# Gate blocks of the merge on one 512-column and one 256-column matmul, with the halves added on VectorE

### What is the reference?

```python
gates = sigmoid(x @ w_in[:, last 4 * 2048 columns])        # (tokens, 4, 2048)
merged = sum(gates[:, i] * (y[i] @ w_branch[i]) for i in range(4))   # y[i]: (tokens, 1024)
x = layer_norm(alpha * x + merged @ w_out)
```

### Which lines change?

The 64 gate blocks of the merge call product_wide. For each of them ScalarE copies the right half of the bank to the gate's place in SBUF; VectorE adds the left half of the bank to it, in place, and releases the bank; ScalarE takes the sigmoid, in place, one block later. The branch blocks are as before. The other lines of the diff put several semaphores of the branches onto shared ones that count (branch_hi, branch_done, branch_gated in place of c_hi, d_hi, ...); no wait changes its meaning by it.

```diff
@@ TensorE
             def merging(b, i, g):
                 j = i % 6
                 if j < 4:
-                    product(pe, b, xhi, xlo)
+                    product_wide(pe, b)
                     return
-                pe.wait_ge(sem("a_done"), 1)
+                pe.wait_ge(sem("branch_done"), branch("done", "a"))
@@ VectorE
             def merging(b, i, g):
                 lo_only(b, i, g)
                 j, m = i % 6, i // 6
                 if j < 4:
+                    dve.wait_ge(sem("gate_part"), g * 8 + (4 * m + j + 1))
+                    nc.vector.tensor_tensor(gates[m][:, j, :], bank(b.bank)[:, 0:T], gates[m][:, j, :], ALU.add
+                                            ).then_inc(evacuated[b.bank], 1)
                     return
@@ ScalarE
                     if j == 0:
 
                         act.wait_ge(sem("gates_free"), 2 * g + m + 1)
-                    nc.scalar.activation(gates[m][:, j, :], bank(b.bank)[:, 0:T], ACT.Sigmoid
-                                         ).then_inc(evacuated[b.bank], 1)
+                    nc.scalar.copy(gates[m][:, j, :], bank(b.bank)[:, T:2 * T]).then_inc(sem("gate_part"), 1)
+                if 0 < j < 5:
+                    last = Block(b.n0 - 1, b.q)
+                    act.wait_ge(evacuated[last.bank], last.uses())
+                    nc.scalar.activation(gates[m][:, j - 1, :], gates[m][:, j - 1, :], ACT.Sigmoid)
                 elif j == 5:
                     col = 2 * g + m
```

More of the change, by code:

```diff
@@ L66, with branch @@
                "squared": ["d", "b", "s0", "s1"], "scaled": ["s0", "s1"], "hi": ["s0", "s1"], "lo": ["s0", "s1"]}
+BRANCHES = {"hi": "cdbaf", "done": "cdbaf", "gated": "dba"}
+def branch(step, name):
+    return BRANCHES[step].index(name) + 1
 def turn(step, name):
@@ L670, in _ @@
                            ).then_inc(sem("bias_ready"), 16)
-            pool.wait_ge(sem("c_done"), 1)
+            pool.wait_ge(sem("branch_done"), branch("done", "c"))
             nc.gpsimd.memset(ain[:, :, 0:PAD], 0.0).then_inc(sem("ain_padded"), 1)
-            pool.wait_ge(sem("d_done"), 1)
+            pool.wait_ge(sem("branch_done"), branch("done", "d"))
             pool.dma_start(sguw[:, :, :].rearrange("p h n -> p (h n)"), sgu_wt).then_inc(sem("sguw_loaded"), 16)
@@ L682, in _ @@
                                     ).then_inc(sem("sguw_masked"), 1)
-            pool.wait_ge(sem("b_done"), 1)
+            pool.wait_ge(sem("branch_done"), branch("done", "b"))
             pool.dma_start(cnt[:, :, :].rearrange("p g n -> p (g n)"), inv_cnt.partition_broadcast(128)
@@ L906, in _ @@
             head_row(1)
-            pe.wait_ge(sem("f_done"), 1)
+            pe.wait_ge(sem("branch_done"), branch("done", "f"))
             for h in range(HEADS):
@@ L1059, in _ @@
             attend_dve(dve, st, "c", cprob, csmall, co, cgate, True, beside_c)
-            dve.wait_ge(sem("c_hi"), 1)
+            dve.wait_ge(sem("branch_hi"), branch("hi", "c"))
             nc.vector.tensor_tensor(ylo[YC][:, :, :], co[:, :, :], yhi[YC][:, :, :].bitcast(f32),
-                                    ALU.subtract).then_inc(sem("c_done"), 1)
+                                    ALU.subtract).then_inc(sem("branch_done"), 1)
             tapped = sem("tapped")
@@ L1106, in _ @@
             dve.wait_ge(sem("norm_out"), turn("out", "d"))
-            nc.vector.tensor_tensor(dacc[:, :, :], dacc[:, :, :], dgate[:, :, :], ALU.mult).then_inc(sem("d_gated"), 1)
+            nc.vector.tensor_tensor(dacc[:, :, :], dacc[:, :, :], dgate[:, :, :], ALU.mult).then_inc(sem("branch_gated"), 1)
             norm_centre(dve, st, "b", bv, WC, stat[0])
             beside_a(4, 5)
-            dve.wait_ge(sem("d_hi"), 1)
+            dve.wait_ge(sem("branch_hi"), branch("hi", "d"))
             nc.vector.tensor_tensor(ylo[YD][:, :, :], dacc[:, :, :], yhi[YD][:, :, :].bitcast(f32),
-                                    ALU.subtract).then_inc(sem("d_done"), 1)
+                                    ALU.subtract).then_inc(sem("branch_done"), 1)
             beside_a(5, 6)
@@ L1134, in _ @@
                 last = nc.vector.tensor_tensor(bug[:, 2 * r:2 * r + 2, :], bug[:, 2 * r:2 * r + 2, :], t, ALU.mult)
-            last.then_inc(sem("b_gated"), 1)
+            last.then_inc(sem("branch_gated"), 1)
             beside_a(9, 10)
-            dve.wait_ge(sem("b_hi"), 1)
+            dve.wait_ge(sem("branch_hi"), branch("hi", "b"))
             nc.vector.tensor_tensor(ylo[YB][:, :, :], bug[:, :, :], yhi[YB][:, :, :].bitcast(f32),
-                                    ALU.subtract).then_inc(sem("b_done"), 1)
+                                    ALU.subtract).then_inc(sem("branch_done"), 1)
             beside_a(10, 11)
@@ L1170, in _ @@
             dve.sem_inc(evacuated[b.bank], 1)
-            dve.sem_inc(sem("a_gated"), 1)
-            dve.wait_ge(sem("a_hi"), 1)
+            dve.sem_inc(sem("branch_gated"), 1)
+            dve.wait_ge(sem("branch_hi"), branch("hi", "a"))
             nc.vector.tensor_tensor(ylo[YA][:, :, :], win_a[:, :, 0:T], yhi[YA][:, :, :].bitcast(f32),
-                                    ALU.subtract).then_inc(sem("a_done"), 1)
+                                    ALU.subtract).then_inc(sem("branch_done"), 1)
             def merging(b, i, g):
@@ L1347, in _ @@
                 nc.vector.tensor_copy(cb[:, g, :], bank(6 + g)[:, 0:384]).then_inc(sem("cb_copied"), 1)
-            dve.wait_ge(sem("f_hi"), 1)
+            dve.wait_ge(sem("branch_hi"), branch("hi", "f"))
             nc.vector.tensor_tensor(mlo[:, 8:16, :], fo[:, :, :], mhi[:, 8:16, :].bitcast(f32),
-                                    ALU.subtract).then_inc(sem("f_done"), 1)
+                                    ALU.subtract).then_inc(sem("branch_done"), 1)
             def group_norm(g, part):
@@ L1639, in _ @@
             act.wait_ge(sem("att_o"), HEADS)
-            nc.scalar.copy(yhi[YC][:, :, :], co[:, :, :]).then_inc(sem("c_hi"), 1)
-            act.wait_ge(sem("c_done"), 1)
+            nc.scalar.copy(yhi[YC][:, :, :], co[:, :, :]).then_inc(sem("branch_hi"), 1)
+            act.wait_ge(sem("branch_done"), branch("done", "c"))
             run("d_gate", to(dgate, ACT.Silu))
@@ L1661, in _ @@
             beside_a(3, 4)
-            act.wait_ge(sem("d_gated"), 1)
-            nc.scalar.copy(yhi[YD][:, :, :], dacc[:, :, :]).then_inc(sem("d_hi"), 1)
+            act.wait_ge(sem("branch_gated"), branch("gated", "d"))
+            nc.scalar.copy(yhi[YD][:, :, :], dacc[:, :, :]).then_inc(sem("branch_hi"), 1)
             norm_square(act, "b", bv, bsq)
@@ L1669, in _ @@
             beside_a(7, 9)
-            act.wait_ge(sem("b_gated"), 1)
-            nc.scalar.copy(yhi[YB][:, :, :], bug[:, :, :]).then_inc(sem("b_hi"), 1)
+            act.wait_ge(sem("branch_gated"), branch("gated", "b"))
+            nc.scalar.copy(yhi[YB][:, :, :], bug[:, :, :]).then_inc(sem("branch_hi"), 1)
             beside_a(9, 12)
@@ L1677, in _ @@
                 split_hi(act, Block(FIRST["a_pool"] + SPLIT))
-            act.wait_ge(sem("a_gated"), 1)
+            act.wait_ge(sem("branch_gated"), branch("gated", "a"))
             act.wait_ge(mm_done, FIRST["a_pool"] + 1)
-            nc.scalar.copy(yhi[YA][:, :, :], win_a[:, :, 0:T]).then_inc(sem("a_hi"), 1)
+            nc.scalar.copy(yhi[YA][:, :, :], win_a[:, :, 0:T]).then_inc(sem("branch_hi"), 1)
             def merging(b, i, g):
@@ L1761, in _ @@
             act.wait_ge(sem("att_o"), 2 * HEADS)
-            nc.scalar.copy(mhi[:, 8:16, :], fo[:, :, :]).then_inc(sem("f_hi"), 1)
+            nc.scalar.copy(mhi[:, 8:16, :], fo[:, :, :]).then_inc(sem("branch_hi"), 1)
             beside_ssd(1, 2)
```

### What does the profiler show before the change?

One profiled execution on the slowest core, in us unless ns is written; L12 is line 12 of the kernel. 1 busy time (PEld: TensorE's weight loads), 2 busy tenths in 40 slices (PEclk: granted clock), 3 DMA queues, 4 the chain that ended last, 5 costly groups with the idle time before them and its releaser, 6 DMA issues.

```text
span 3370.2 us, 54302 instructions
## 1 busy us (share of the span) xinstructions
PE 3250.3 (96%) x21910; PEld 3015.2 (89%) x21910; DVE 2073.6 (62%) x3174; ACT 1511.7 (45%) x2095; POOL 31.1 (1%) x44
## 2 busy tenths in 40 slices
PE   7999998999999997999989999999999999999998
PEld 7999988999999997999879888888888888888886
DVE  3458967545455446455754588766666566666666
ACT  4454444444444334434434544454444444444444
POOL 0000000000000000000000000000000000000000
PEclk9999999999999998999999999999999999999999
DMA  9334534455555542433344466656666766666663
GB/s 278 142 133 175 187 125 168 176 187 178 183 185 178 191 157 100 175 113 125 114 150 146 166 210 211 211 191 226 232 233 236 290 242 239 247 239 247 239 223 133
DMA packets 108258, 638.77 MB, mean 190 GB/s; under 512 B 11616, under 2 KB 28160, under 8 KB 38960
## 3 DMA queue, kind: packets, MB, share of 16 engines
q1 hardware_dynamic: 100368, 591.44, 49.5%
q0 software_dynamic: 7472, 44.57, 3.8%
q10 hardware_dynamic: 240, 0.25, 0.0%
HBM read 597.42 MB, written 38.80 MB: 189 GB/s over the span
## 4 chain that ended last, share of the span: by engine, by line
PE 91%; DVE 6%; ACT 2%; DMA 1%; issue 1%; DVEq 0%; ACTq 0%; SPq 0%
PE bank L376 14%; PE bank L359 14%; PE bank L361 14%; PE bank L360 14%; PE bank L377 7%; PE bank L1010 7%; PE bank L1009 7%; PE bank L1008 7%; PE bank L977 2%; DVE wlo L344 1%; PE bank L503 1%; DMA raw<-stream 1%; ACT whi L338 1%; PE bank L500 1%; DVE dacc L1078 1%
## 5 line engine op out<-in xcount | busy, mean ns | idle before, releaser
L344 DVE TENSOR_TENSOR wlo<-raw,whi 128x1024 fp32r<-128x1024 f32 x1056 | 1289.0, 1225 | 1191.7 <-ACT whi L338 1190.5
L338 ACT CAST whi<-raw 128x1024 fp32r<-128x1024 f32 x1056 | 1104.8, 1049 | 1308.7 <-PE bank L361 783.9
L359 PE MATMUL bank<-xboth,whi 128*128 128x256 f32 x3312 | 947.9, 286 | 43.4 <-DVE xboth L1239 24.1
L360 PE MATMUL bank<-xboth,whi 128*128 128x256 f32 x3312 | 941.7, 284 | 0.0
L361 PE MATMUL bank<-xboth,wlo 128*128 128x256 f32 x3312 | 941.7, 284 | 0.0
L376 PE MATMUL bank<-xboth,whi 128*128 128x512 f32 x2048 | 727.0, 399 | 0.0
L359 PEld LDWEIGHTS bank<-xboth,whi 128*128 128x128 f32 x3312 | 640.8, 193 | 46.3 <-issue 40.0
L360 PEld LDWEIGHTS bank<-xboth,whi 128*128 128x128 f32 x3312 | 640.8, 193 | 0.3
L361 PEld LDWEIGHTS bank<-xboth,wlo 128*128 128x128 f32 x3312 | 640.2, 193 | 0.0
L377 PE MATMUL bank<-xboth,wlo 128*128 128x256 f32 x2048 | 573.1, 280 | 0.0
L376 PEld LDWEIGHTS bank<-xboth,whi 128*128 128x128 f32 x2048 | 384.7, 188 | 89.7
(11 more groups left out here) (348 smaller groups left out, 2970.0 us busy)
## 6 DMA issues: line engine op xcount, KB each, us to landing
raw<-stream SPq DMA_DIRECT2D x528, 1024.0 KB, 4.8
up_activations<-ust SPq DMA_DIRECT2D x128, 128.0 KB, 5.1
gate_matrix<-gstage POOLq DMA_DIRECT2D x8, 2048.0 KB, 14.3
gslice<-gate_matrix POOLq DMA_DIRECT2D x8, 2048.0 KB, 10.7
uin<-up_activations SPq DMA_DIRECT2D x32, 512.0 KB, 5.6
relative_band<-cband POOLq DMA_DIRECT2D x1, 3072.0 KB, 36.6
xraw<-xt SPq DMA_DIRECT2D x1, 2048.0 KB, 7.9
cbias<-relative_band POOLq DMA_DIRECT2D x1, 2048.0 KB, 21.5
```

Source lines behind the costliest of these rows:

```text
L338: nc.scalar.copy(whi[b.half][:, k, :], raw[b.raw][:, k, :]).then_inc(hi_done, 1)
L344: nc.vector.tensor_tensor(wlo[b.half][:, k, :], raw[b.raw][:, k, :], whi[b.half][:, k, :].bitcast(f32), ALU.subtract).then_inc(lo_done, 1)
L359: nc.tensor.matmul(o, whi[b.half][:, k, :], rhi[:, r, :], start=i == 0, stop=False)
L360: nc.tensor.matmul(o, whi[b.half][:, k, :], rlo[:, r, :], start=False, stop=False)
```

### How fast was the old version?

| what | value |
|---|---|
| median of three runs | 3373.84 us |
| time of the profiled execution | 3371.92 us |
| its span in the trace | 3370.2 us |
| TensorE matmul, busy | 3250.3 us (96%) |
| VectorE, busy | 2073.6 us (62%) |
| ScalarE, busy | 1511.7 us (45%) |
| share of TensorE in the chain that ended last | 91% |
| gate sigmoids: number, start of first and of last | 64, 602.3 us, 1132.5 us |

### Faster or slower?

The edit hardly moved the run time (-0.2%).

The changed kernel takes 3367.26 us, the median of 17 runs (3364.83 to 3368.62); the kernel before, in 17 runs beside them, takes 3373.86 us. The ratio is 0.998, with a 95% interval from 0.9973 to 0.9987: 6.6 us or 0.2% faster.

The account below looks back on a forecast made before the run. TensorE was taken to bound the merge: 0.0065 us saved a tile, over 16 tiles and 62 gate blocks, gives 6.5 us (0.19%), with the added copies and additions off its path. Forecast 3367.3 us, range 3363 to 3371.5.

Parts of the forecast that it names:

- the two likeliest outcomes: Whole kernel: within 0.2% of the time before, chance 0.55, and faster, chance 0.40.
- TensorE sets the time of the merge: Merge: TensorE busy for 539.36 of 540 us at full granted clock, VectorE for 276 us, ScalarE for 240 us.
- Both forms push 768 columns a tile, and only the small cost of one matmul goes away: Gate blocks on TensorE: 0.360 us a tile narrow, 0.3535 wide as read off the up blocks, a gain of 0.0065 us.
- 62 of the 64 gate blocks count: Start of the merge: two gate blocks run ahead while TensorE waits for split weights, so 6.5 us gained, not 6.7.
- 23 us of copies more on ScalarE and 27 us of additions on VectorE cost nothing: Gate blocks: a 0.365 us copy and a 0.42 us addition each, off TensorE's path in half idle engines.
- the forecast's way to a slower kernel: Merge: VectorE splits weights later, TensorE waits 0.2 us a block, 12.8 us lost, about 3380 us; chance of slower 0.05.

### Why was the prediction right?

Forecast were 3367.3 us and, at 0.55, a result within 0.2% of the time before; measured were 3367.26 us and a ratio of 0.998 (0.9973 to 0.9987). The gain was 0.196%, and its interval reaches to both sides of 0.2%, so the runs do not decide between the two likeliest outcomes. That the two times agree to 0.04 us is luck: the interval alone is some 2.4 us wide to either side, and two small misses partly cancelled: a tile gained 0.0069 us where 0.0065 was forecast, and 0.4 us of that went into a longer wait at the start of the merge. The main cause of the 6.6 us is that TensorE, which sets the time of the whole merge, needs 0.3531 us for a weight tile in the wide form and 0.3600 in the narrow one. With three matmuls put back in the gate blocks, and everything else of the change kept, the kernel took 3373.39 us against 3373.45 before: the whole gain was gone.

- *TensorE sets the time of the merge.* Right: it is busy for 470.0 of 470 us between 650 and 1120 us, before and after.
- *Both forms push 768 columns a tile, and only the small cost of one matmul goes away; 9.90 us for 28 pairs of the up blocks (those of the second transformer block, which had the wide form already) give 0.3535 us.* Right in kind. The merge's own pairs average 0.3531, so the saving was 0.0069 us a tile and not 0.0065. That it is so small has two parts. Among its like a matmul takes its columns at 2.4 GHz and 0.0133 us more, at 256 columns (0.1200 us, in the merge of the kernel before) as at 512 (0.2267 us, in the down blocks at the end of the kernel), at a granted clock of 1.00 in both. By these figures, an estimate, one matmul fewer would be worth 0.0133 us a tile; but a wide and a narrow matmul in turn take 0.0064 us more than each among its like, and half of the worth is lost again. The price read from pairs held both parts; one worked out from either size alone would have missed. That the up blocks could stand for the merge was luck in one part: their pairs cost 0.3533 us where they run alone, as in the rows read, but 0.3490 in the part in which small fp32 matmuls are put between them. Rows taken from there would have forecast some 11 us.
- *62 of the 64 gate blocks count, since the first two run ahead of a wait.* Nearly right. 64 x 16 x 0.0069 = 7.1 us; TensorE's one wait for split weights at the start of the merge grew from 0.8 us to 1.2, and the stage became 6.7 us shorter.
- *23 us of copies more on ScalarE and 27 us of additions on VectorE cost nothing.* Right: they were busy for 24.5 and 25.6 us more between 600 and 1140 us, and with the copy and the addition left out the kernel took 3366.88 us, and the merge 517.6 us either way. TensorE never waited for the split weights of a later block, so the forecast's way to a slower kernel, 0.2 us lost in each of 64 blocks, did not open.
- *The time after the merge doesn't change.* This was taken for granted, and holds to 0.1 us in 2197.

The Trainium skill, page "TensorE: Matmul & The Clock Gate", section "Wait — 56ns, not 53.3ns?", gives a matmul at the full clock its columns over 2.4 GHz and about 2.5 ns more. By that figure, an estimate, one matmul less on each of 1024 tiles would be worth 2.6 us. The measurement decides and differs: 256 columns take 0.1200 us here, 13 ns above their 0.1067 us at 2.4 GHz, and the stage gained 6.7 us.

What stays open is why a pair in turn costs 0.0064 us more than 0.2267 + 0.1200. Laying the high and the low part of x side by side, so that the wide matmul reads one run of 512 columns, changed nothing (3367.0 us), putting the eight wide matmuls of half a block first and the eight narrow ones behind them gave back 0.0039 us a tile in the merge (3359.62 us in all). So the order is a part of it; whatever keeps wide matmuls of the merge at 0.2306 us, where those of the down blocks take 0.2267, was not found. Nor do the runs tell how much of the price is the matmul's and how much that of the weight load that comes with each.

### What carries over to other kernels?

To join two matmuls that share their weights into one wide one saves no columns, only what one matmul costs beside them, here 7 ns of 360; it pays only where TensorE never rests and the engines that must add the halves do. Take the price from the distance between the starts of neighbours in the same mix of sizes, over a long stretch, and compare two stages by a landmark on either side of each, since two executions of the same code can differ by 2 us elsewhere. Matmuls that accumulate into one bank can be put in another order behind the first one, which has start set, and runs of one size were cheaper here than sizes in turn: with them the kernel took 3359.62 us and not 3367.26.

### What did the runs show of the hardware?

- In the merge of the kernel before, where all matmuls are narrow, the distance between them is 0.1200 us in every one of 3999 cases. With a wide and a narrow one in turn the distances vary: 0.224 to 0.241 us behind a wide one, 0.113 to 0.120 behind a narrow one, 0.2361 + 0.1170 on average. The same matmuls in runs of eight take 0.2306 and 0.1189.
- Matmuls of one size among their like took 13.3 ns more than their columns at 2.4 GHz, whether 256 columns (0.1200 us) or 512 (0.2267 us, down blocks), at a granted clock of 1.00.
- Between small fp32 matmuls (2240 to 2590 us) the same pairs took 0.3490 us on average, where no small matmul stood right before them, and not 0.3533, and the price of three matmuls in place of two rose from 0.12 us a block to 0.17.
- A moving operand of 512 columns in two runs, 16 KB apart, costs the same as one in a single run: 0.2361 us in both layouts.
